# Feed-forward first projections: seven products of sums of blocks for eight block products, and the second projection in two half contractions

## The diff under test

The contraction (1024) and the token axis (512) are each cut in two, and the gate and up columns of a slab are the two blocks of the output, so a slab is a 2x2 by 2x2 block product. The first 5 slabs of a feed-forward stay as they were ("plain"). The other 17 ("seven") form four sums of weight blocks on VectorE (`vector_sums`) and multiply them, and three of the blocks themselves, with seven blocks of x: 7 units of 4 chunks x 3 parts = 84 matmuls of 256 columns. The x blocks are normalized and split once per feed-forward (`vector_x`, `scalar_x`) during slabs 0 to 2, with the four sums of x blocks among them. The seven products are joined by accumulation in PSUM and by copies and additions (`scalar_seed`, `scalar_keep`, `vector_join`). Gate and up then need no scaling by the norm. The weights of the sums are split as three 512-wide blocks beside the two halves of the slab. The second projection is done in two halves: after 11 hidden chunks all 8 output chunks take their first half of the contraction and are added to h, and after the other 11 the second half. Places in scratch memory move.

```diff
+    PLAIN, HALF, BLOCK, COLS = 5, FC // 2, KC // 2, S // 2
+    UNITS = 7
+    A11, S1, S2, A12, S3, S4, A22 = range(UNITS)
...
+        for half in range(2):
+            for j in range(half * self.HALF, (half + 1) * self.HALF):
+                self.add("plain" if j < self.PLAIN else "seven", j, at_in + j, SLAB)
+            for c in range(KC):
+                self.add("deep", (c, half), at_out + 2 * c + half, FSLAB)
...
+    def tensor_unit(self, s, u, out, start):
+        for n in range(self.BLOCK):
+            left, right = self.parts(s, u, n), (self.bh[:, u, n, :], self.bl[:, u, n, :])
+            for a, c in ((0, 0), (0, 1), (1, 0)):
+                mm = self.k.nc.tensor.matmul(out, left[a], right[c], start=start and n + a + c == 0,
+                                             stop=n == self.BLOCK - 1 and a == 1, skip_group_check=True)
+        return mm
+
+    def tensor_seven(self, pe, s):
+        k, n = self.k, self.nth(s)
+        gate, up, third = self.banks(s)
+        for u, out in enumerate((gate, third, up, gate, up, third, up)):
+            if n == 0:
+                pe.wait_ge(*self.x_lo.at(u + 1))
+            if u == self.A11:
+                pe.wait_ge(*self.unit_lo.at(2 * n + 1))
+            elif u == self.S2:
+                pe.wait_ge(*self.unit_lo.at(2 * n + 2))
+            elif u == self.A12:
+                pe.wait_ge(k.split_done, self.slabs[s].g + 1)
+            if u == self.S2:
+                pe.wait_ge(*self.seeded.at(n + 1))
+            elif u == self.S3:
+                pe.wait_ge(*self.joined.at(2 * n + 1))
+            elif u == self.A22:
+                pe.wait_ge(*self.joined.at(2 * n + 2))
+            mm = self.tensor_unit(s, u, out, u < self.S2)
+            mm.then_inc(self.part.sem if u < self.A22 else k.slab_used, 1)
...
+    def scalar(self, act):
+        k = self.k
+        for s, slab in enumerate(self.slabs):
+            now, ahead = self.seven(s + 1), self.seven(s + 2)
...
+            if ahead is None:
+                if self.more(s):
+                    k.high(act, slab.g + 2)
+            else:
+                self.scalar_ready(act, ahead)
+                self.scalar_second(act, ahead)
...
+            self.scalar_x(act, s)
+            if now is not None:
+                self.scalar_seed(act, now)
+            if ahead is not None:
+                self.scalar_first(act, ahead)
+            if now is not None:
+                self.scalar_keep(act, now)
+            if ahead is not None:
+                self.scalar_sums(act, ahead)
+            if now is not None:
+                self.scalar_silu(act, now, 0)
+                self.scalar_silu(act, now, 1)
...
+    def vector(self, dve):
+        k, nc = self.k, self.k.nc
+        for s, slab in enumerate(self.slabs):
+            now, ahead = self.seven(s + 1), self.seven(s + 2)
...
+            elif slab.kind == "seven":
+                self.vector_hidden(dve, s)
+            else:
+                self.vector_add(dve, s)
+            if ahead is not None:
+                self.vector_sums(dve, ahead)
+            elif self.more(s):
+                k.low(dve, slab.g + 2)
...
+                dve.wait_ge(k.hh_ready, self.n0 + slab.j + 1)
+                nc.vector.tensor_tensor(hl, product, hh.bitcast(F32), ALU.subtract).then_inc(k.hl_ready, 1)
...
+            self.vector_x(dve, s)
+            if now is not None:
+                self.vector_join(dve, now, 0)
+            if ahead is not None:
+                self.vector_first(dve, ahead)
+                self.vector_rests(dve, ahead)
+            if now is not None:
+                self.vector_join(dve, now, 1)
+            if ahead is not None:
+                self.vector_second(dve, ahead)
...
+    def vector_hidden(self, dve, s):
+        k, slab = self.k, self.slabs[s]
+        silu, product = self.hidden(slab.j, F32)
+        dve.wait_ge(k.act_done, self.a0 + slab.j + 1)
+        dve.wait_ge(k.slab_used, slab.g + 1)
+        dve.wait_ge(*self.joined.at(2 * self.nth(s) + 2))
+        k.nc.vector.tensor_tensor(product, k.ps[:, slab.jobs[1].bank, :], silu, ALU.mult).then_inc(k.bank_free, 1)
+
+    def vector_sums(self, dve, s):
...
+        dve.wait_ge(k.loaded[g % k.RAWS], 16 * (g // k.RAWS + (g % k.RAWS > 0)))
+        dve.wait_ge(k.slab_used, g - 1)
+        k.nc.vector.tensor_tensor(s3, a11, a21, ALU.subtract).then_inc(self.summed.sem, 1)
+        k.nc.vector.tensor_tensor(a21, a21, a22, ALU.add).then_inc(self.summed.sem, 1)
+        dve.wait_ge(*self.summed.at(4 * n + 2))
+        k.nc.vector.tensor_tensor(s2, a21, a11, ALU.subtract).then_inc(self.summed.sem, 1)
+        dve.wait_ge(*self.summed.at(4 * n + 3))
+        k.nc.vector.tensor_tensor(s4, a12, s2, ALU.subtract).then_inc(self.summed.sem, 1)
...
+    def vector_join(self, dve, s, second):
+        k, n = self.k, self.nth(s)
+        gate, up, third = self.banks(s)
+        dve.wait_ge(*self.kept.at(n + 1))
+        dve.wait_ge(*self.part.at(6 * n + (5 if second else 3)))
+        k.nc.vector.tensor_tensor(self.last_quarter(s) if second else third, up, self.fifth(s), ALU.add) \
+            .then_inc(self.joined.sem, 1)
...
     def ffn(self, name, x, next_x, sides=(), first=False):
-        k = self.k
-        hh, hl = (k.scratch(f"hidden_{n}", [P, FC, S], at, F32R) for n, at in (("hi", 0), ("lo", 45056)))
-        hidden = SwigluOut(hh, hl, k.scratch("silu_gate", [P, 2, S], 90112), k.scratch("hidden", [P, 2, S], 94208))
-        return Project(k, [Run(FC, self.at(f"{name}_in"), SLAB, self.x(self.a), hidden),
-                           Run(2 * KC, self.at(f"{name}_out"), FSLAB, (hh, hl, S), AddOut(0.5, next_x), "deep",
-                               extra=hidden)], x, Norm(k, x), sides, first)
+        return Ffn(self.k, (self.at(f"{name}_in"), self.at(f"{name}_out")), x, self.gain(f"{name}_norm"), next_x, sides, first)
```

More of the change, by code:

```diff
@@ L2515, in __init__ @@
         self.k, self.memT = k, memT
-        self.mem = k.scratch("memory_in", [P, KC, M], 73728)
-        self.squares = k.scratch("memory_squares", [P, KC, M], 81920)
+        self.mem = k.scratch("memory_in", [P, KC, M], 81920)
+        self.squares = k.scratch("memory_squares", [P, KC, M], 90112)
         self.sum = k.mrow
@@ L3189, in make, with __init__, add, seven @@
                                           k.c("ident", at + 32, HEADS2)[half], ALU.add))
+class Slab:
+    def __init__(self, kind, j, g, jobs):
+        self.kind, self.j, self.g, self.jobs = kind, j, g, jobs
+class Ffn(Stage):
+    PLAIN, HALF, BLOCK, COLS = 5, FC // 2, KC // 2, S // 2
+    UNITS = 7
+    A11, S1, S2, A12, S3, S4, A22 = range(UNITS)
+    def __init__(self, k, name_at, x, gain, next_x, sides=(), first=False):
+        self.k, self.x, self.gain, self.next_x, self.first = k, x, gain, next_x, first
+        self.norm, self.sides = Norm(k, x), list(sides)
+        for side in self.sides:
+            side.of = self
+        at_in, at_out = name_at
+        self.slabs = []
+        self.g0 = k.claim("slab", 2 * (self.HALF + KC))
+        for half in range(2):
[3 more added lines that the diff above has]
+                self.add("deep", (c, half), at_out + 2 * c + half, FSLAB)
+        self.sevens = [s for s, a in enumerate(self.slabs) if a.kind == "seven"]
+        n = len(self.sevens)
+        self.n0, self.a0, self.p0 = k.claim("hidden", FC), k.claim("act", FC), k.claim("plain_hidden", self.PLAIN)
+        self.summed = Signal(k, "attend_neg", 4 * n)
+        self.unit_hi, self.unit_lo = Signal(k, "attend_hi", 2 * n), Signal(k, "attend_lo", 2 * n)
+        self.part = Signal(k, "attend_z", 6 * n)
+        self.seeded, self.kept = Signal(k, "attend_exp", n), Signal(k, "attend_p", n)
+        self.joined = Signal(k, "attend_inv", 2 * n)
+        self.x_made = Signal(k, "attend_y", 8)
+        self.x_hi, self.x_lo = Signal(k, "attend_pt_first", 7), Signal(k, "attend_pt_a", 7)
+        shape = [P, self.UNITS, self.BLOCK, self.COLS]
+        self.bh = k.scratch("x_blocks_hi", shape, 0, F32R)
+        self.bl, self.bx = (k.scratch(n, shape, 28672, dt) for n, dt in (("x_blocks_lo", F32R), ("x_blocks", F32)))
+        shape = [P, self.HALF - 1, 2, S]
+        self.hid = {dt: k.scratch(n, shape, 57344, dt) for dt, n in ((F32R, "hidden_parts"), (F32, "hidden"))}
+        self.free = {dt: a[:, self.PLAIN:].rearrange("p j n s -> p (j n) s") for dt, a in self.hid.items()}
+        self.b12 = k.scratch("x_block_12", [P, self.BLOCK, self.COLS], 57344 + 4 * 4096)
+        self.spare = {dt: k.at(n, [P, 16, S], k.xa_at, dt) for dt, n in ((F32R, "x_area_parts"), (F32, "x_area"))}
+        self.high_slots = k.wh[:].rearrange("p h (n c) -> p (h n) c", c=S)
+        self.fifths = k.at("fifth_product", [P, 2, self.COLS], k.xa_at + 6 * 2048)
+    def add(self, kind, j, at, width):
+        k, g = self.k, self.g0 + len(self.slabs)
+        k.order.append((at, width))
+        if kind == "plain":
```

(277 more changed lines are left out.)

## What the kernel has to compute

```python
def rms_norm(x, gain, eps=RMS_EPS):
    xf = x.astype(F32)
    y = xf * lax.rsqrt(jnp.mean(xf * xf, axis=-1, keepdims=True) + eps)
    return (y * gain.astype(F32)).astype(x.dtype)

def swiglu_ffn(x, w_in, w_out):          # w_in 1024 x 5632, w_out 2816 x 1024
    gate, up = jnp.split(x @ w_in, 2, axis=-1)
    return (jax.nn.silu(gate) * up) @ w_out

for l in range(DEPTH):                   # DEPTH = 2
    h = h + 0.5 * swiglu_ffn(rms_norm(h, ffn1_norm[l]), ffn1_w_in[l], ffn1_w_out[l])
    h = h + hybrid_mixer(...)
    h = h + memory_cross_attention(...)
    h = h + 0.5 * swiglu_ffn(rms_norm(h, ffn2_norm[l]), ffn2_w_in[l], ffn2_w_out[l])
# two layers of the second network follow (attention, projections, gates)
```

## Baseline

| | us |
|---|---|
| median of 3 executions | 3155.71 |
| their range | 3155.42 to 3159.25 |
| profiled execution | 3159.39 |
| its span | 3157.7 |
| TensorE busy | 3126.5 (99%) |
| VectorE busy | 1660.3 (53%) |
| ScalarE busy | 1362.1 (43%) |

### One profiled run, no edit

One profiled execution on the slowest core, in us unless ns is written; L12 is line 12 of the kernel. 1 busy time (PEld: TensorE's weight loads), 2 busy tenths in 40 slices (PEclk: granted clock), 3 DMA queues, 4 the chain that ended last, 5 costly groups with the idle time before them and its releaser, 6 DMA issues.

```text
span 3157.7 us, 39646 instructions
## 1 busy us (share of the span) xinstructions
PE 3126.5 (99%) x16862; PEld 2565.1 (81%) x16862; DVE 1660.3 (53%) x2255; ACT 1362.1 (43%) x1755; POOL 184.8 (6%) x222
## 2 busy tenths in 40 slices
PE   9999999999999999999999999999999999999999
PEld 7888887888788888888887798788888886788777
DVE  5443348854544433444347856544434558554684
ACT  5222238654432223222236744432323657554673
POOL 0000001300000000000000210000000004100050
PEclk9999999999999999999999999999999999999999
DMA  4222221132122222222221113122222221132202
GB/s 171 105 89 92 99 81 67 42 107 94 67 94 93 85 101 108 93 94 91 101 89 68 65 44 128 59 94 94 96 94 108 80 94 41 62 105 90 84 30 85
DMA packets 49519, 275.05 MB, mean 87 GB/s; under 512 B 5312, under 2 KB 8896, under 8 KB 26304
## 3 DMA queue, kind: packets, MB, share of 16 engines
q1 hardware_dynamic: 49344, 272.53, 24.3%
HBM read 270.41 MB, written 2.10 MB: 86 GB/s over the span
## 4 chain that ended last, share of the span: by engine, by line
PE 92%; DVE 4%; ACT 2%; issue 1%; DMA 0%; POOL 0%; DVEq 0%; SPq 0%; ACTq 0%; POOLq 0%
PE banks L348 82%; PE banks L1671 1%; PE banks L2623 1%; PE banks L2664 1%; ACT weights L3004 1%; DVE weights L3052 1%; PE banks L1707 1%; PE banks L1686 1%; PE banks L1837 1%; PE banks L1656 0%; DVE weights_turned L3073 0%; PE banks L1850 0%; PE banks L3319 0%; PE banks L466 0%; DVE slab_lo L323 0%
## 5 line engine op out<-in xcount | busy, mean ns | idle before, releaser
L348 PE MATMUL banks<-x_hi,slab_hi 128*128 128x512 f32 x2560 | 1006.7, 393 | 3.1 <-DVE x_lo L435 2.1
L348 PE MATMUL banks<-x_hi,slab_lo 128*128 128x512 f32 x2560 | 997.4, 390 | 0.0
L348 PE MATMUL banks<-x_lo,slab_hi 128*128 128x512 f32 x2560 | 997.0, 389 | 0.0
L316 ACT ACTIVATE slab_hi<-slab_raw 128x2048 fp32r<-128x2048 f32 (+2 forms) x274 | 479.7, 1751 | 889.9 <-PE banks L348 889.9
L323 DVE TENSOR_TENSOR slab_lo<-slab_raw,slab_hi 128x2048 fp32r<-128x2048 f32 (+2 forms) x270 | 563.4, 2087 | 412.1 <-ACT slab_hi L316 412.0
L348 PEld LDWEIGHTS banks<-x_hi,slab_hi 128*128 128x128 f32 x2560 | 481.0, 188 | 111.8 <-issue 8.9
L348 PEld LDWEIGHTS banks<-x_lo,slab_hi 128*128 128x128 f32 x2560 | 481.0, 188 | 101.3 <-issue 2.9
L348 PEld LDWEIGHTS banks<-x_hi,slab_lo 128*128 128x128 f32 x2560 | 480.9, 188 | 101.0
L348 PE MATMUL banks<-hidden_hi,slab_hi 128*128 128x512 f32 x704 | 273.9, 389 | 0.0
L348 PE MATMUL banks<-hidden_lo,slab_hi 128*128 128x512 f32 x704 | 273.9, 389 | 0.0
L348 PE MATMUL banks<-hidden_hi,slab_lo 128*128 128x512 f32 x704 | 273.9, 389 | 0.0
(11 more groups left out here) (402 smaller groups left out, 4078.1 us busy)
## 6 DMA issues: line engine op xcount, KB each, us to landing
slab_raw<-slabs SPq DMA_DIRECT2D x195, 1024.0 KB, 4.8
slab_raw<-slabs SPq DMA_DIRECT2D x64, 704.0 KB, 3.9
slab_raw<-slabs SPq DMA_DIRECT2D x16, 640.0 KB, 3.8
h<-xT SPq DMA_DIRECT2D x8, 256.0 KB, 5.8
memory<-memT SPq DMA_DIRECT2D x2, 1024.0 KB, 5.9
out<-h SPq DMA_DIRECT2D x7, 256.0 KB, 4.8
constants<-con SPq DMA_DIRECT2D x1, 1412.5 KB, 10.4
slab_raw<-slabs SPq DMA_DIRECT2D x4, 256.0 KB, 5.2
```

The source lines that it names most:

```text
L316: self.nc.scalar.activation(self.wh[:, g % self.HIGHS, 0:w], self.raw[:, g % self.RAWS, 0:w], ACT.Copy).then_inc(self.hi_ready, 1)
L348: mm = self.nc.tensor.matmul(out, left[a], right[c], start=start and n == 0, stop=stop and n == 2)
```

## Measured

The edit cost 0.51% of the run time.

The kernel after takes 3173.12 us (median of 4 executions, 3171.94 to 3173.66), the kernel before 3156.09 us on the same chip: a ratio of 1.0051, 95% interval 1.0034 to 1.0069. It is 17.0 us slower. The profiled executions differ by less (spans of 3170.2 and 3157.7 us), because the profiled execution of before lost 3 us in a stage that the change doesn't touch (1594.71 to 2090.62, 495.91 us at a mean granted clock of 0.99, where the kernel after took 492.91 us at 1.00).

What follows compares the result with a forecast made beforehand. TensorE sets the feed-forwards' pace; a VectorE loop tied to it puts changed slabs at 10.25 us. 68 slabs gain 0.63 us each, 43 us, less 2 us for the x blocks: 3115 us, 8 times in 10 between 3098 and 3143.

Steps and rivals of the forecast that it cites:

- TensorE's own time per slab: Seven-product slabs of the feed-forwards: 84 matmuls of 256 columns take 10.07 us against 10.88; 68 slabs give 55 us.
- VectorE in the seven-product slabs: VectorE's added work per seven-product slab: about 9.2 us in 10.07, with a slab taken at 10.25 us.
- this loop: Seven-product slab: product to second join about 8.0 us, last unit 1.44 us, plus handshakes; 10.1 to 10.4 us.
- The handshakes: Hand-overs between engines in the loop of a seven-product slab: some 0.1 us each.
- the 43 of the forecast: Gain over all 68 seven-product slabs: 0.63 us each at 10.25 us a slab, 43 us in all.
- the step that failed: Blocks of x, made by VectorE in each feed-forward's first three slabs: 2 us taken off the gain.
- The way to the other side that the prediction named: VectorE's in-order chain takes 11.1 us a slab, 68 slabs lose 0.2 us each, about 3170 us; slower overall 0.09.

## Looking back

### Why the prediction was wrong

The change was forecast to save about 41 us, 3115 us in all (3098 to 3143), and the kernel came out at 3173.1 us, 17.0 us slower than before (ratio 1.0051, interval 1.0034 to 1.0069).

**The main cause.** The seven blocks of x that the new slabs multiply are made on VectorE in slabs 0 to 2 of each feed-forward, in program order between the duties of those plain slabs. With them the chain of VectorE and ScalarE up to the first seven-product slab is longer than TensorE's work. In the trace of the second feed-forward TensorE took 60.6 us from the norm's product to the third unit of the first seven-product slab, where its own work is 46.4 us. With the half clock behind the last wait, 2.3 us, TensorE was 16.5 us late. A kernel that leaves out VectorE's work on the x blocks, with TensorE doing all its matmuls, took 3121.0 us, 52.1 us less than the changed kernel: that alone turns the loss of 17 us into a gain of 35 us.

**TensorE's own time per slab: right.** 84 matmuls of 256 columns were put at 10.07 us, from 48 of them that took 5.76 us in the trace of before; they took 10.08 us. 68 slabs at 10.881 - 10.079 = 0.802 us give 54.6 us. Two matmuls of 256 columns take 240.0 ns, 13 ns more than one of 512, and so halving the columns doesn't halve the time. The Trainium skill, in "TensorE: Matmul & The Clock Gate", section "Back-to-back issue gap", puts the gap of isolated matmuls at N / 2.4 + 2.5 ns, by which 256 and 512 columns are estimated at 109.2 and 215.8 ns, and a stream of matmuls with a weight load for each at about 131 ns for 512 columns. The trace has 120.0 and 226.7 ns, with a weight load for each: 11 ns above the first rule at either width and far from the second figure; the measurement decides.

**VectorE in the seven-product slabs: not the limit, an error on the safe side.** A slab was taken at 10.25 us because of a loop on VectorE from the hidden product through the second join to TensorE's last unit. It was 10.08 us, with no wait of TensorE in eleven slabs, so this loop did not set the pace. VectorE was busy 42.44 us of 50.00 there, 8.6 us a slab against 9.2 estimated. The handshakes, put at 0.1 us each, show in the chain as 0.02 us between VectorE and ScalarE and 0.14 us ahead of TensorE. The slabs gave back 54.6 us instead of the 43 of the forecast, and these 11.6 us hid a part of the miss.

**The x blocks: the step that failed.** I took off "2 us for the blocks of x, which VectorE makes in the first three slabs of each feed-forward". No sum stood behind the 2 us. The lateness was 16.5 us in the second feed-forward, and over all four 54.6 + 17.0 = 71.6 us. The first, which also does the memory's work, has the largest share, about 21 us: the norm behind it starts 7.35 us later than before, although its slabs should have given back 13.65. Of the 71.6 us, 52.1 went with the x blocks' work. Three things were missing from the term:
- The work. Between the norm's arrival and that third unit VectorE was busy 47.60 us of 58.04; in a stretch of 53.0 us at this place before it was 25.58. 19.7 us of it are the x blocks, 7 low parts at 1.22 us, 4 sums at 1.22 us and 16 scalings (6.7 us busy). The prediction never set them beside the room. From the norm's arrival (885.31) to TensorE's third unit of the first seven-product slab there is room for 43.8 us (46.4 less 2.6) without a loss, and VectorE's busy time alone was 47.60 us.
- The waits in the chain. Once VectorE lags, ScalarE's silu and then its high part of the slab two ahead start only behind VectorE's first scaling of the slab, and VectorE stands idle until they are done: 6.3 us for that and 10.4 us in all (58.04 - 47.60) in this stretch. Busy times don't contain that. With the high part ahead of silu on ScalarE, the same work took 3153.9 us, 19.3 us less, and a pass through slab 1 took 11.77 us instead of 13.76.
- The place. Work counts if it stands ahead of what TensorE waits for. TensorE's third unit waits for a copy of the gate bank. With three of the seven low parts moved behind that copy the kernel took 3158.2 us, 14.9 us less; with the work of all seven left out, 3144.4 us.

**The change of regime.** That copy stands on ScalarE behind the high part of the last plain slab's product, and so behind VectorE's chain. The prediction priced the handshakes of a steady slab only. Moved ahead, it gives 12.4 us back in the changed kernel (3160.7 us) and 9.2 us in the one without VectorE's work on the x blocks (3111.8 us). This is the smaller part.

**The clock.** It wasn't in the sum. The granted clock fell to 0.50 behind two of TensorE's waits in the second feed-forward, and the spell behind the last one, from which on TensorE set the pace, added 2.3 us; the other lay ahead of further waits for the chain and should have added nothing. The same page of the Trainium skill, section "What's actually happening", has half rate as the default and activity as what releases it. By that rule a TensorE that stood can come back slow, and the trace agrees for the wait of 5.3 us: 1.00 before it, 0.50 for some 5 us from its end. Behind the wait of 2.2 us in the same feed-forward the clock was 1.00.

**The way to the other side that the prediction named** was the wrong place: a steady slab of 11.1 us, and 3170 us. The time came close to that by luck, as the seven-product slabs ran at 10.08 us and the loss lay ahead of them.

What stays open: 10 us between the 3111.8 us, without VectorE's work on the x blocks and with the early copy, and the 3101.5 us that 3156.1 - 54.6 would give. The trace says where they are: the norm behind the first feed-forward starts at 374.29 us against 381.59 before, 7.3 us gained of 13.65, and the other three take 347.6 us each, 1.2 above their matmuls. Only the first has long waits there (2.6 and 1.8 us), and the rest of its loss wasn't taken apart. The best kernel that computes everything is the one with the high part ahead of silu, 3153.9 us, a ratio to before of 0.9990 (0.9981 to 1.0000); the reorderings weren't tried together, nor was another engine for the x blocks.

### What to carry to other kernels

When a change trades matmuls for preparation, add up the preparation over the stretch between the point where its input is there and the first instruction that needs it, and lay that sum, with the waits between the engines of the chain, against the room in that stretch alone; the steady state can fit well, as here, and the start can eat the gain. If two engines hand work to each other in program order, put first on each what the other waits for, even if that order cost nothing while both ran ahead. A cut in columns is worth what the distance between matmuls of the new width says, here 120.0 against 226.7 ns.

### What the runs showed of the hardware

The granted clock of 0.50 came behind waits of TensorE as short as 2.2 us (with VectorE's work on the x blocks left out, in the window 920 to 922 us, TensorE having waited from 917.0 to 919.2), but not behind each of that length. In the changed kernel it stayed at 1.00 behind a wait of 2.2 us (window 934 to 936 us). With the copy ahead, which changes nothing of a feed-forward up to there, it was 0.50 behind that very wait in the second feed-forward and 1.00 in the third. Behind waits of 1.0 and 1.2 us it stayed at 1.00, and behind one of 5.3 us it was 0.50 for some 5 us. So one trace doesn't tell where such a spell falls. It costs most where TensorE sets the pace behind it: 2.3 us behind the last wait of the changed kernel's second feed-forward.
